# Where the rotary columns of queries and keys are read: from the projection's PSUM bank, or from an fp32 copy that ScalarE makes

## The chip, the cores and the metric

The kernel runs on the 8 cores of one Trainium2 chip, one sequence of the batch on each core. The metric is the device time of the slowest core in microseconds (us), the median of several runs. In the profile, PE is TensorE's matmul, PEld its weight load, DVE is VectorE, ACT is ScalarE, POOL is GpSimd, SP is SyncE.

## The reference

One encoder layer over x (8, 4096, 1024): a mixer, a layer norm, a gated MLP, a layer norm. The change lies in the mixer, where 12 heads of 64 columns are projected and the first 16 columns of each head of the queries and keys are rotated.

```python
def apply_partial_rope(t, positions):
    half = ROPE_DIM // 2                       # 8; ROPE_DIM is 16
    inv_freq = ROPE_THETA ** (-jnp.arange(half, dtype=jnp.float32) / half)
    ang = positions.astype(jnp.float32)[:, None, :, None] * inv_freq
    cos, sin = jnp.cos(ang), jnp.sin(ang)
    tf = t.astype(jnp.float32)
    x1, x2 = tf[..., :half], tf[..., half:ROPE_DIM]
    out = jnp.concatenate([x1 * cos - x2 * sin, x2 * cos + x1 * sin, tf[..., ROPE_DIM:]], axis=-1)
    return out.astype(t.dtype)

def hybrid_mixer(x, positions, w_in, ...):
    q, k, v, c_val, c_gate = jnp.split(x @ w_in, [768, 1536, 2304, 2560], axis=-1)
    q = apply_partial_rope(heads(q), positions)
    k = apply_partial_rope(heads(k), positions)
    # 12 heads of dilated sliding-window attention (three patterns), a conv module beside them
    ...
    return mixed @ w_out
```

## The kernel before

The kernel goes through three stages: a front stage, a fused attention stage and the MLP stage. The projection is done in three passes of two head pairs each, 32 tiles of 128 tokens to a pass, so T counts 96 tiles: the first 32 belong to the front stage, the other 64 are spread between the steps of the attention. For each tile TensorE projects queries and keys into one PSUM bank (QK, 512 columns: 8 heads of 64) and the values into another (VV), and later transposes the rotated tile (TT). ScalarE copies the whole QK bank to bf16, then VectorE multiplies its rotary columns by cosines and sines, reading them from the same bank, and writes the sum over the copy's rotary columns. Banks are handed on in turn, three of them in the front stage (a QK bank goes to the next tile's QK) and two in the attention stage (a QK bank goes to the TT of the tile before). Each engine works in program order, and a turn starts when the one that held its bank has been read.

Of the kernel before, what the change touches and what calls it, by code (L numbers as in the profile page):

```python
# [6 lines left out]
F32 = mybir.dt.float32  # L7
BF16 = mybir.dt.bfloat16
I32 = mybir.dt.int32
ALU = mybir.AluOpType  # L10
AF = mybir.ActivationFunctionType
# [14 lines left out]
def AP(t, off, dims):  # L26
    return bass.AP(t, off, [list(d) for d in dims])
# [220 lines left out]
def build():  # L248
# [27 lines left out]
    with contextlib.ExitStack() as st:  # L276
        def sb(stack, name, shape, dt):
            return stack.enter_context(nc.sbuf_tensor(name, shape, dt))

        def sem(name):  # L280
            return st.enter_context(nc.semaphore(name))
# [5 lines left out]
        ps = st.enter_context(nc.psum_tensor("ps", [128, 4096], F32))  # L287
        psb = ps.bitcast(BF16)

        def bank(b, n=512):  # L290
            return ps[:, b * 512: b * 512 + n]
# [14 lines left out]
        with contextlib.ExitStack() as su:  # L306
            uTb = sb(su, "u_uTb", [128, 2, S + 32], BF16)
            dg = sb(su, "u_dg", [128, 2, 31, 128], BF16)
            sb(su, "u_pad", [128, 256], BF16)
            with contextlib.ExitStack() as sB:  # L310
                cva = [sb(sB, "b_cva%d" % i, [128, 512], F32) for i in range(4)]
                sq = [sb(sB, "b_sq%d" % i, [128, 512], F32) for i in range(2)]
                m2 = sb(sB, "b_m2", [128, 512], F32)
                rstd = sb(sB, "b_rstd", [128, 512], F32)
                cn = [sb(sB, "b_cn%d" % i, [128, 512], F32) for i in range(2)]
                cx = [sb(sB, "b_cx%d" % i, [128, 512], F32) for i in range(2)]
                ce = [sb(sB, "b_ce%d" % i, [128, 512], F32) for i in range(2)]
                co = [sb(sB, "b_co%d" % i, [128, 512], BF16) for i in range(2)]
            winf = sb(su, "p_winf", [128, 8, 768], BF16)
            xs = [sb(su, "p_xs%d" % i, [128, 8, 128], BF16) for i in range(4)]  # L320
            qk = [sb(su, "p_qk%d" % i, [128, 512], BF16) for i in range(2)]
            vt = [sb(su, "p_vt%d" % i, [128, 2, 192], BF16) for i in range(4)]
            qs = [sb(su, "p_qs%d" % i, [128, 4, 512], BF16) for i in range(2)]
            ra = [sb(su, "p_ra%d" % i, [128, 8, 16], F32) for i in range(2)]
            rb = [sb(su, "p_rb%d" % i, [128, 8, 16], F32) for i in range(2)]
            with contextlib.ExitStack() as sa:
                pos_i = sb(sa, "r_pos_i", [128, NT], I32)
                pos_f = sb(sa, "r_pos_f", [128, NT], F32)
                invf = sb(sa, "r_invf", [128, 8], F32)
                th = sb(sa, "r_th", [128, 2, NT, 8], F32)  # L330
                kf = sb(sa, "r_kf", [128, 2, NT, 8], F32)
                ki = sb(sa, "r_ki", [128, 2, NT, 8], I32)
                sn = sb(sa, "r_sn", [128, 2, NT, 8], F32)
                win0 = sb(sa, "a_win0", [128, 8, 1280], BF16)
                xf = [sb(sa, "a_xf%d" % i, [128, D], F32) for i in range(4)]
                xb = [sb(sa, "a_xb%d" % i, [128, D], BF16) for i in range(2)]
                xT = [sb(sa, "a_xT%d" % i, [128, 4, 8, 128], BF16) for i in range(2)]
                sgt = [sb(sa, "a_sg%d" % i, [128, 512], F32) for i in range(2)]
            qt = [sb(su, "c_qt%d" % i, [128, S], BF16) for i in range(2)]
            kt = [sb(su, "c_kt%d" % i, [128, S], BF16) for i in range(2)]  # L340
            v1 = sb(su, "c_v1", [128, 32, 192], BF16)
            v4 = sb(su, "c_v4", [128, 8, 4, 192], BF16)
            v16 = [sb(su, "c_vw%d" % i, [128, 2, 16, 192], BF16) for i in range(2)]
            pt = [sb(su, "c_pt%d" % i, [128, 1024], BF16) for i in range(4)]
            pt16 = [sb(su, "c_pw%d" % i, [128, 16 * 384], BF16) for i in range(2)]
            rd = [sb(su, "c_rd%d" % i, [128, 512], F32) for i in range(2)]
            ms = [sb(su, "c_ms%d" % i, [128, 512], BF16) for i in range(2)]
# [32 lines left out]
        a_cast, a_xtr, a_xev, a_pj, a_cp, a_rp = [sem("a_" + n) for n in ("cast", "xtr", "xev", "pj", "cp", "rp")]  # L380
        a_rot, a_vev, a_qktr, a_qkev = [sem("a_" + n) for n in ("rot", "vev", "qktr", "qkev")]
# [37 lines left out]
        turn_bank, turn_prev = {}, {}  # L419
# [22 lines left out]
        n = 1  # L442
# [11 lines left out]
        def wait_turn(e, a):  # L454

            prev = turn_prev[a]
            if prev is None:
                return
            kind, x = prev
            if kind == "QK":  # L460
                e.wait_ge(a_rot, x + 1)
            elif kind == "VV":
                e.wait_ge(a_vev, x + 1)
            elif kind == "TT":
                e.wait_ge(a_qkev, 2 * x + 2)
            elif kind == "CV":
                e.wait_ge(b_sq, x + 1)
            elif kind == "CM":
                e.wait_ge(b_n1, 2 * x + 2)
            elif kind == "CQ":  # L470
                e.wait_ge(b_var, x + 1)

        def pe_qk(e, T):
            wait_turn(e, ("QK", T))
            if T < 32:
                e.wait_ge(a_xev, T + 1)
            else:
                e.wait_ge(l_xs[T % 4], 16 * ((T - 32) // 4 + 1))
            for dc in range(8):
                if T == 0:  # L480
                    e.wait_ge(l_win[dc], 16)
                if T in (32, 64):
                    e.wait_ge(l_wf[dc], 16 * (T // 32))
                i = e.matmul(bank(turn_bank[("QK", T)]), lhsT=xT[T // 4 % 2][:, T % 4, dc, :] if T < 32 else xs[T % 4][:, dc, :],  # L484
                             rhs=(win0 if T < 32 else winf)[:, dc, 0:512], start=(dc == 0), stop=(dc == 7))
            i.then_inc(a_pj, 1)

        def pe_vv(e, T):
            wait_turn(e, ("VV", T))
            for dc in range(8):  # L490
                i = e.matmul(bank(turn_bank[("VV", T)], 256), lhsT=xT[T // 4 % 2][:, T % 4, dc, :] if T < 32 else xs[T % 4][:, dc, :],  # L491
                             rhs=(win0 if T < 32 else winf)[:, dc, 512:768], start=(dc == 0), stop=(dc == 7))
            i.then_inc(a_pj, 1)

        def pe_tt(e, T):
            wait_turn(e, ("TT", T))
            e.wait_ge(a_rot, T + 1)
            for c in range(4):
                i = e.transpose(out=bank16(turn_bank[("TT", T)], 512)[:, c * 128:(c + 1) * 128],
                                in_=qk[T % 2][:, c * 128:(c + 1) * 128], identity=ident[:])  # L500
            i.then_inc(a_qktr, 1)
# [221 lines left out]
        def act_qk(e, T):  # L723
            e.wait_ge(a_pj, 2 * T + 1)
            if T >= 2:
                e.wait_ge(a_qktr, T - 1)
            e.activation(out=qk[T % 2][:], in_=bank(turn_bank[("QK", T)]), func=AF.Copy).then_inc(a_cp, 1)  # L727

        def act_front(e):
# [39 lines left out]
        def act_fused(e):  # L769
            for kind, x in seq:  # L770
# [9 lines left out]
                elif kind == "L":  # L780
# [8 lines left out]
                    e.activation(out=r_[num, :], in_=r_[num, :], func=AF.Exp, scale=-1.0).then_inc(t_rden, 1)  # L789
                elif kind == "qk":  # L790
                    act_qk(e, x)
                elif kind == "cv":
                    tg, cc = divmod(x, 2)
# [121 lines left out]
            e.wait_ge(c_rope, ROPE_TO_SIN + 4)  # L915

        def dve_rot(e, T):
            tt, o = T % 32, turn_bank[("QK", T)] * 512
            a, b = ra[T % 2], rb[T % 2]

            def pv3(lo, n):
                return AP(ps, o + lo, [[4096, 128], [64, 8], [1, n]])

            def csb(off, n):
                return AP(cs, tt * 32 + off, [[NT * 32, 128], [0, 8], [1, n]])

            e.wait_ge(a_cp, T + 1)
            if T >= 2:
                e.wait_ge(a_rot, T - 1)
            e.tensor_tensor(out=a[:], in0=pv3(0, 16), in1=csb(0, 16), op=ALU.mult)  # L930
            e.tensor_tensor(out=b[:, :, 0:8], in0=pv3(8, 8), in1=csb(16, 8), op=ALU.mult)
            e.tensor_tensor(out=b[:, :, 8:16], in0=pv3(0, 8), in1=csb(24, 8), op=ALU.mult).then_inc(a_rp, 1)
            e.wait_ge(a_rp, T + 1)
            e.tensor_tensor(out=AP(qk[T % 2], 0, [[512, 128], [64, 8], [1, 16]]), in0=a[:], in1=b[:], op=ALU.add).then_inc(a_rot, 1)

        def dve_vv(e, T):
# [156 lines left out]
        n_x1b, n = [], 0  # L1093
# [333 lines left out]
```

## Time and profile before

| what | value |
|---|---|
| time, median of 3 runs | 2160.6 us (2156.82 to 2162.92) |
| the profiled execution's own time | 2166.22 us |
| its span, slowest core (core 1) | 2164.7 us; the cores 2128.0 to 2164.7 us |
| granted TensorE clock, cores 0 to 7 | 0.954 to 0.972 of full speed |
| busy share of the span | PE 89%, PEld 53%, DVE 53%, ACT 40%, POOL 20% |
| chain that ended last, by engine | PE 68%, DVE 9%, issue 8%, ACT 6%, DMA 5% |

The span is that of the slowest core in the one profiled execution, and the shares are averages over all stages. The chain that ended last follows the work back from the last instruction; "issue" is time in which an engine waited for nothing that the profile shows. Matmuls are pipelined, so a busy PE is not PE at its peak. A wait for several semaphores is put down to the one that came last.

### The profile page before, as it was taken

To read this page: it belongs to the slowest core of one execution; us is meant where nothing else is said; L and a number is where in the kernel's file an instruction comes from. 1 tells how busy PE (TensorE), PEld (TensorE's weight loads), DVE (VectorE), ACT (ScalarE), POOL (GpSimd) and SP (SyncE) were. 2 spreads that over 40 slices of the span, in tenths; PEclk is the share of its full clock that TensorE was granted. 3 is DMA by queue.
4 is the path that set the end of the run, shared out by engine and by line. 5 is a ranking of instruction groups with operands and counts; after the bars stand their busy time and mean duration, and the time that the engine had idled before them with its cause. 6 is when DMAs were issued, how large, how long until landed. Compare 5 with 4: busy or idle time off the path is not lost.

```text
span 2164.7 us, 43718 instructions; the slowest of 8 cores (2128.0 to 2164.7 us)
## 1 busy us (share of the span) xinstructions
PE 1923.5 (89%) x15296; PEld 1150.0 (53%) x15296; DVE 1146.9 (53%) x2089; ACT 868.6 (40%) x1245; POOL 424.8 (20%) x745
## 2 busy tenths in 40 slices
PE   5898799698998998883599999999999999999996
PEld 3454466365664655462255555555546555565562
DVE  4454456266654554452365564755646656465552
ACT  3332355365656776672133232332323323233230
POOL 9200310503113040402301202102021020210202
PEclk9999999799999999975699999999999999999998
DMA  8873885955936253236753553535535345353441
GB/s 191 203 208 101 220 163 170 127 168 136 194 105 118 63 69 113 57 68 127 192 165 126 175 174 122 177 131 168 183 122 174 134 158 193 113 177 117 149 141 59
DMA packets 240295, 311.24 MB, mean 144 GB/s; under 512 B 140752, under 2 KB 177744, under 8 KB 238416
## 3 DMA queue, kind: packets, MB, share of 16 engines
q1 hardware_dynamic: 170032, 249.70, 37.6%
q0 software_dynamic: 70048, 58.73, 14.2%
q8 instruction: 128, 2.10, 0.4%
q14 instruction: 87, 0.71, 0.1%
HBM read 261.19 MB, written 83.89 MB: 159 GB/s over the span
## 4 chain that ended last, share of the span: by engine, by line
PE 68%; DVE 9%; issue 8%; ACT 6%; DMA 5%; SPq 2%; POOL 1%; DVEq 0%; ACTq 0%; POOLq 0%
PE ps L718 14%; PE ps L701 10%; PE ps L707 10%; PE ps L484 8%; PE ps L579 5%; PE ps L679 5%; PE ps L636 4%; PE ps L619 2%; PE ps L491 2%; DVE d_tt L1082 2%; DVE d_aT L1041 2%; DVE d_y L1063 2%; PE ps L603 2%; DMA d_mx<-mixTd 2%; PE ps L615 2%
## 5 line engine op out<-in xcount | busy, mean ns | idle before, releaser
L707 PE MATMUL ps<-d_x1T,d_wb 128*128 128x512 bf16 x1408 | 336.0, 380 | 27.1 <-DVE d_aT L1041 27.1
L701 PE MATMUL ps<-d_x1T,d_wb 128*128 128x258 bf16 x2816 | 346.0, 274 | 1.3 <-POOL d_x1T L1207 1.3
L857 ACT ACTIVATE d_tt<-ps,s_pp 128x512 f32<-128x512 f32 x176 | 136.8, 777 | 499.6 <-PE ps L701 499.6
L701 PEld LDWEIGHTS ps<-d_x1T,d_wb 128*128 128x128 bf16 x2816 | 275.2, 98 | 73.2 <-issue 1.5
L718 PE MATMUL ps<-d_wfo_b,d_aT 128*128 128x512 bf16 x1408 | 305.2, 379 | 0.0
L1155 POOL TENSOR_TENSOR c_pw<-c_pw,s_m 128x768 bf16<-128x768 bf16 x72 | 121.5, 1701 | 690.0 <-ACT c_pw L779 689.8
L1082 DVE SCALAR_TENSOR_TENSOR d_tt<-ps,s_pp,d_tt 128x512 f32<-128x512 f32 x176 | 131.9, 749 | 193.5 <-ACT d_tt L857 193.5
L718 PEld LDWEIGHTS ps<-d_wfo_b,d_aT 128*128 128x128 bf16 x1408 | 137.7, 98 | 166.2
L707 PEld LDWEIGHTS ps<-d_x1T,d_wb 128*128 128x128 bf16 x1408 | 131.2, 97 | 171.4 <-issue 34.8
L992 DVE TENSOR_TENSOR c_pt<-c_pt,s_m 128x1024 bf16<-128x1024 bf16 (+1 forms) x192 | 127.9, 666 | 146.9 <-ACT c_pt L779 145.7
L579 PE MATMUL ps<-c_qt,c_kt 64*128 64x64 bf16 (+3 forms) x1992 | 174.0, 229 | 21.2 <-ACT c_pt L779 14.9
L779 ACT ACTIVATE c_pt<-ps 128x1024 bf16<-128x1024 f32 (+1 forms) x192 | 184.2, 989 | 14.6 <-PE ps L579 13.1
L579 PEld LDWEIGHTS ps<-c_qt,c_kt 64*128 64x128 bf16 x1992 | 125.5, 116 | 109.6 <-issue 100.0
L844 ACT ACTIVATE d_junk<-d_y 128x1024 bf16<-128x1024 f32 x64 | 67.2, 1050 | 275.4 <-DVE d_y L1055 275.4
L679 PE MATMUL ps<-d_wout_b,d_mx 128*128 128x512 bf16 x512 | 123.9, 398 | 48.5 <-DMA d_mx<-mixTd 46.4
L484 PE MATMUL ps<-p_winf,p_xs 128*128 128x512 bf16 x512 | 129.0, 394 | 27.2 <-DMA p_winf<-w_in 18.8
L1055 DVE SCALAR_TENSOR_TENSOR d_y<-d_x1r,ps 128x512 f32<-128x512 f32 x64 | 44.0, 688 | 203.0 <-PE ps L718 203.0
L1085 DVE SCALAR_TENSOR_TENSOR d_tt<-ps,s_pp,d_tt 128x512 f32<-128x512 f32 x176 | 132.1, 750 | 18.6
L1183 POOL TENSOR_TENSOR d_stt<-d_stt 128x1 f32<-128x1 f32 x64 | 30.0, 469 | 538.8 <-DVE d_y L1055 538.6
L636 PE MATMUL ps<-u_uTb,u_dg 128*128 128x512 bf16 x496 | 123.8, 393 | 12.6 <-DVE b_cn L1014 12.6
L727 ACT ACTIVATE p_qk<-ps 128x512 bf16<-128x512 f32 x96 | 57.2, 596 | 170.5 <-PE ps L484 169.9
L930 DVE TENSOR_TENSOR p_ra<-ps,s_cs 128x128 f32<-128x128 f32 x96 | 27.8, 289 | 180.5 <-ACT p_qk L727 180.4
(129 smaller groups left out, 2538.1 us busy)
## 6 DMA issues: line engine op xcount, KB each, us to landing
d_wb<-wfis SPq DMA_DIRECT2D x176, 512.0 KB, 4.4
a_xf<-x SPq DMA_DIRECT2D x32, 512.0 KB, 5.9
p_xs<-xTd SPq DMA_DIRECT2D x64, 256.0 KB, 4.6
d_xr<-x SPq DMA_DIRECT2D x32, 512.0 KB, 7.1
x1d<-d_y POOLq DMA_DIRECT2D x32, 512.0 KB, 5.8
d_x1r<-x1d SPq DMA_DIRECT2D x32, 512.0 KB, 4.0
out<-d_y POOLq DMA_DIRECT2D x32, 512.0 KB, 3.9
wfis<-w_fi POOLq DMA_DIRECT2D x44, 256.0 KB, 8.3
```

The lines of the kernel that those rows point to most:

```text
L484: i = e.matmul(bank(turn_bank[("QK", T)]), lhsT=xT[T // 4 % 2][:, T % 4, dc, :] if T < 32 else xs[T % 4][:, dc, :], rhs=(win0 if T < 32 el ...
L579: i = e.matmul(ps[:, o + col: o + col + n], lhsT=k_, rhs=q_, start=True, stop=True)
L636: i = e.matmul(bank(turn_bank[("CV", n)]), lhsT=dg[:, cc, j, :], rhs=uTb[:, cc, tg * 512 + 1 + j: tg * 512 + 513 + j], start=(j == 0), sto ...
L679: i = e.matmul(bank(ring_bank(r)), lhsT=mx[j % 3][:, c, :], rhs=wout_b[:, c, half * 512:(half + 1) * 512], start=(c == 0), stop=(c == 7))
L701: i = e.matmul(bank(2 * (n % 2) + half, 258), lhsT=w[:, dc, 0:128], rhs=x1Ts[:, dc, half * 256: half * 256 + 258], start=(dc == 0), stop=( ...
L707: i = e.matmul(bank(4 + n % 2), lhsT=w[:, dc, 128:256], rhs=x1Ts[:, dc, 1:513], start=(dc == 0), stop=(dc == 7))
L718: i = e.matmul(bank(ring_bank(r)), lhsT=aT[:, c, k * 128:(k + 1) * 128], rhs=wfo_b[:, c, half * 512:(half + 1) * 512], start=(c == 0), sto ...
L779: e.activation(out=p, in_=src, func=AF.Exp, scale=0.125).then_inc(t_exp, 1)
L857: e.activation(out=tt_[n % 3][:], in_=AP(ps, (n % 2) * 1024 + 1, [[4096, 128], [512, 2], [1, 256]]), func=AF.Identity, scale=pp[:, 72 + c ...
L992: e.tensor_tensor(out=p, in0=p, in1=m, op=ALU.mult).then_inc(t_mkD, 1)
L1082: e.scalar_tensor_tensor(out=t_[:], in0=AP(ps, (n % 2) * 1024, [[4096, 128], [512, 2], [1, 256]]), scalar=pp[:, 72 + c * 3: 72 + c * 3 + 1 ...
L1085: e.scalar_tensor_tensor(out=t_[:], in0=AP(ps, (n % 2) * 1024 + 2, [[4096, 128], [512, 2], [1, 256]]), scalar=pp[:, 72 + c * 3 + 2: 72 + c ...
```

## The change

ScalarE makes two copies of each QK bank: first the rotary columns, 8 blocks of 16, in fp32 into a new buffer (`rq`, two of them), then the whole bank in bf16 as before. VectorE's three products read `rq` instead of the bank, and its sum waits for the second copy. The bank is handed on after ScalarE's second copy (`a_cp` at 2x + 2) instead of after VectorE's sum (`a_rot`). `a_cp` counts two for each tile.

```diff
--- before.py
+++ after.py
@@ -321,6 +321,7 @@
             qk = [sb(su, "p_qk%d" % i, [128, 512], BF16) for i in range(2)]
             vt = [sb(su, "p_vt%d" % i, [128, 2, 192], BF16) for i in range(4)]
             qs = [sb(su, "p_qs%d" % i, [128, 4, 512], BF16) for i in range(2)]
+            rq = [sb(su, "p_rq%d" % i, [128, 8, 16], F32) for i in range(2)]
             ra = [sb(su, "p_ra%d" % i, [128, 8, 16], F32) for i in range(2)]
             rb = [sb(su, "p_rb%d" % i, [128, 8, 16], F32) for i in range(2)]
             with contextlib.ExitStack() as sa:
@@ -458,7 +459,7 @@
                 return
             kind, x = prev
             if kind == "QK":
-                e.wait_ge(a_rot, x + 1)
+                e.wait_ge(a_cp, 2 * x + 2)
             elif kind == "VV":
                 e.wait_ge(a_vev, x + 1)
             elif kind == "TT":
@@ -724,6 +725,8 @@
             e.wait_ge(a_pj, 2 * T + 1)
             if T >= 2:
                 e.wait_ge(a_qktr, T - 1)
+                e.wait_ge(a_rot, T - 1)
+            e.activation(out=rq[T % 2][:], in_=AP(ps, turn_bank[("QK", T)] * 512, [[4096, 128], [64, 8], [1, 16]]), func=AF.Copy).then_inc(a_cp, 1)
             e.activation(out=qk[T % 2][:], in_=bank(turn_bank[("QK", T)]), func=AF.Copy).then_inc(a_cp, 1)
 
         def act_front(e):
@@ -915,22 +918,19 @@
             e.wait_ge(c_rope, ROPE_TO_SIN + 4)
 
         def dve_rot(e, T):
-            tt, o = T % 32, turn_bank[("QK", T)] * 512
-            a, b = ra[T % 2], rb[T % 2]
-
-            def pv3(lo, n):
-                return AP(ps, o + lo, [[4096, 128], [64, 8], [1, n]])
+            tt, q_, a, b = T % 32, rq[T % 2], ra[T % 2], rb[T % 2]
 
             def csb(off, n):
                 return AP(cs, tt * 32 + off, [[NT * 32, 128], [0, 8], [1, n]])
 
-            e.wait_ge(a_cp, T + 1)
+            e.wait_ge(a_cp, 2 * T + 1)
             if T >= 2:
                 e.wait_ge(a_rot, T - 1)
-            e.tensor_tensor(out=a[:], in0=pv3(0, 16), in1=csb(0, 16), op=ALU.mult)
-            e.tensor_tensor(out=b[:, :, 0:8], in0=pv3(8, 8), in1=csb(16, 8), op=ALU.mult)
-            e.tensor_tensor(out=b[:, :, 8:16], in0=pv3(0, 8), in1=csb(24, 8), op=ALU.mult).then_inc(a_rp, 1)
+            e.tensor_tensor(out=a[:], in0=q_[:], in1=csb(0, 16), op=ALU.mult)
+            e.tensor_tensor(out=b[:, :, 0:8], in0=q_[:, :, 8:16], in1=csb(16, 8), op=ALU.mult)
+            e.tensor_tensor(out=b[:, :, 8:16], in0=q_[:, :, 0:8], in1=csb(24, 8), op=ALU.mult).then_inc(a_rp, 1)
             e.wait_ge(a_rp, T + 1)
+            e.wait_ge(a_cp, 2 * T + 2)
             e.tensor_tensor(out=AP(qk[T % 2], 0, [[512, 128], [64, 8], [1, 16]]), in0=a[:], in1=b[:], op=ALU.add).then_inc(a_rot, 1)
 
         def dve_vv(e, T):
```

## Rows read from the trace of the kernel before

**Rows 1.** Chain of waits, core 1, 150 to 190 us: start us, us, what.
```profile
151.21 0.61 ACT p_qk L727
...
151.98 0.29 DVE p_ra L930
...
152.63 0.30 DVE p_qk L934
152.94 0.24 issue
```

**Rows 2.** TensorE's waits, whole span: us in total, times, longest us.
```profile
PE ps L499 <- DVE p_qk L934: 27.8, 32, 2.1
...
PE ps L484 <- DVE p_qk L934: 14.7, 22, 1.7
```

**Rows 3.** Costliest groups of the page: ScalarE's copy, and its exponentials.
```profile
L779 ACT ACTIVATE c_pt<-ps 128x1024 bf16<-128x1024 f32 (+1 forms) x192 | 184.2, 989 | 14.6 <-PE ps L579 13.1
...
L727 ACT ACTIVATE p_qk<-ps 128x512 bf16<-128x512 f32 x96 | 57.2, 596 | 170.5 <-PE ps L484 169.9
```

## The prediction

> Where the change acts, TensorE sets the pace: it works through tiles of tokens and stops only where a bank of queries and keys is still held. In the first stage each tile's projection of queries and keys lands in the same bank as that of the tile before, so the next one starts when ScalarE's copy and then VectorE's rotation are through: 0.61 us of copy, from 151.98 to 152.93 us of rotation, 0.24 us of issue [rows 1]. In the attention stage the transposes meet the same release through the bank of the projection before them. Together TensorE waited 14.7 us in 22 matmuls of the projection and 27.8 us in 32 transposes for it, 0.67 and 0.87 us each [rows 2].
>
> The change takes the rotation (about 1.0 us with its gaps) out of that release and puts one more copy into it. The copy of 512 columns takes 596 ns on average, one of up to 1024 takes 989 [rows 3]; 128 columns should take about 0.3 us, an estimate from these rows. The bank is thus free some 0.7 us earlier. In the first stage that covers the whole wait, since other work of TensorE already fills the rest: 14.7 us off. Of the transposes' waits, 32 times 0.7 gives 22 us off. That is 37 us at most. ScalarE gains 96 times 0.3, 29 us of work; it is busy for 40% of the span and in the attention stage about half of the time, so most of that is hidden, but the copies stand between the exponentials that the scores wait for. I let a third come back as later waits: 25 us net, 2136 us.
>
> The strongest way to no gain: each of the 64 copies in the attention stage delays an exponential by 0.3 us, 19 us in all, the next wait takes the rest of the removed ones, and the time ends at 2164 us.
>
> I predict 2136 us, range 2120 to 2153 us; chances: faster 0.87, same 0.08, slower 0.05.

## The result and the profile after

The changed kernel takes 2153.8 us (median of 9 runs) against 2161.3 us for the kernel before on the same chip; the ratio is 0.9961 (95% interval 0.9944 to 0.9977), so 0.39% faster, about 8 us. The forecast was 2136 us, 25 us less than before, with a range of 2120 to 2153 us: the measured time lies 18 us above it and just outside the range. Runs in which one half of the chip was disturbed are left out of all ratios here, and where a series had many of them its time is given by the runs compared.

The first stage does what was forecast. Part of the chain of waits after, on core 4, from the same stretch as [rows 1]:

```profile
157.72 1.67 PE ps L485 x7
159.39 0.87 PE ps L492 x8
160.27 0.45 PE ps L514 x8
160.71 0.22 PE ps L500 x4
160.94 1.73 PE ps L485 x8
```

From one projection of queries and keys (L485) to the next there is only TensorE's own work: the values, the transposes of x, the transposes of the rotated tile. The links through ScalarE and VectorE of [rows 1] are gone, and issue has fallen to 1.9% of these 40 us.

TensorE's waits after, whole span, core 4, against [rows 2] (us in total, times, longest us):

```profile
PE ps L485 <- DVE p_vt L940: 25.5, 25, 3.6
...
PE ps L485 <- DMA p_xs<-xTd: 7.0, 2, 5.2
...
PE ps L500 <- ACT p_qk L730: 4.2, 7, 1.1
...
PE ps L485 <- ACT p_qk L730: 0.4, 1, 0.4
```

The two waits of [rows 2], 27.8 us in the transposes and 14.7 us in the projection, are down to 4.2 and 0.4 us, now for ScalarE's copy. But the projection now waits 25.5 us for `p_vt`, VectorE's emptying of the bank of the values. Before, on core 1, that row read:

```profile
PE ps L484 <- DVE p_vt L940: 4.2, 8, 1.0
```

Where it comes from shows in the timeline of the changed kernel in the attention stage, on core 4 (start us, us, engine, line; in brackets the idle time before and what ended it):

```profile
467.16 0.59 ACT L730 ACTIVATE p_qk<-ps 128x512 bf16<-128x512 f32 x1
...
467.44 0.29 DVE L929 TENSOR_TENSOR p_ra<-p_rq,s_cs 128x128 f32<-128x128 f32 x1 [2.76 <-ACT p_rq L729]
...
468.16 0.38 PE L500 MATMUL ps<-s_ident,p_qk 128*128 128x128 bf16 x4
468.17 0.29 DVE L934 TENSOR_TENSOR p_qk<-p_ra,p_rb 128x128 bf16<-128x128 f32 x1 [0.17 <-DVE p_rb L931]
468.49 0.42 DVE L940 CAST p_vt<-ps 128x256 bf16<-128x256 f32 x1
...
469.39 1.67 PE L485 MATMUL ps<-p_winf,p_xs 128*128 128x512 bf16 x7 [0.84 <-DVE p_vt L940]
```

The transposes (L500) pass while the rotation is still running; that is the change at work. But the next thing in TensorE's order is the projection of the next tile, whose bank held the values of this one. VectorE empties it (L940) only behind the rotation (L929 to L934), so TensorE stands for 0.84 us there instead.

By stretches, as means of the eight cores of one profiled execution each (worked out from each core's views: from the start to the front stage's last matmul, to the first scores, to the last transpose of a rotated tile, to the first matmul of the MLP stage, to the end), in us. The names of the experiments are explained below.

| kernel | front | to first scores | attention, to last transpose | to MLP | MLP |
|---|---|---|---|---|---|
| before | 208.9 | 29.7 | 381.6 | 386.5 | 1144.2 |
| after | 193.5 | 24.9 | 385.6 | 387.6 | 1142.7 |
| front stage only | 191.5 | 30.0 | 379.6 | 385.8 | 1143.5 |
| attention stage only | 207.3 | 24.8 | 387.6 | 388.0 | 1143.7 |
| values first | 191.8 | 24.4 | 383.0 | 387.1 | 1142.8 |
| no second copy | 190.6 | 25.2 | 392.8 | 388.0 | 1145.1 |
| rotation last | 191.4 | 24.1 | 367.7 | 389.6 | 1143.5 |

The five kernels that share the changed front stage differ there by up to 3 us (190.6 to 193.5), so a difference of that size between two lines shows nothing by itself.

TensorE's waits within the attention stretch, the same means, in us:

| kernel | transposes, for the rotation | transposes, for ScalarE's copy | projection, for the values' bank | values' projection, for the transposes' bank | projection, for the load of x |
|---|---|---|---|---|---|
| before | 20.9 | 0 | 4.5 | 0 | 0.5 |
| after | 0 | 2.5 | 22.2 | 0 | 5.7 |
| front stage only | 20.1 | 0 | 5.0 | 0 | 0.1 |
| attention stage only | 0 | 2.5 | 22.6 | 0 | 5.2 |
| values first | 2.5 | 2.5 | 6.9 | 13.2 | 6.4 |
| no second copy | 0 | 2.0 | 26.6 | 0 | 6.1 |
| rotation last | 6.8 | 2.6 | 7.2 | 0 | 5.2 |

The table leaves out the projection's wait for the load of its weights: 14.1 to 15.4 us in the first four kernels, 12.0 with values first, 16.2 with no second copy, 11.0 with rotation last.

The front stage is 15 us shorter after and the attention stretch 4 us longer. The profiled execution of before took 2166.2 us, 5 us over its median, and that of after 2151.7 us, 2 us under it, so the sums of the first two lines, 17 us apart, overstate the gain.

### The profile page after: what moved, and what is told of

Same layout as the page of the kernel before. It is cut to its first block, busy times and chain, and to the rows that moved or that the text cites. A ratio compares the mean times of both kernels' runs of the same rounds, so it can differ in the third digit from the quotient of the medians.

```text
span 2149.8 us, 43790 instructions; the slowest of 8 cores (2113.6 to 2149.8 us)
## 1 busy us (share of the span) xinstructions
PE 1896.2 (88%) x15082; PEld 1146.9 (53%) x15296; DVE 1156.6 (54%) x2089; ACT 884.2 (41%) x1341; POOL 423.0 (20%) x745
## 4 chain that ended last, share of the span: by engine, by line
PE 68%; DVE 9%; issue 9%; ACT 6%; DMA 5%; SPq 2%; POOL 1%; DVEq 0%; ACTq 0%; POOLq 0%
PE ps L719 14%; PE ps L702 10%; PE ps L708 10%; PE ps L485 7%; PE ps L580 5%; PE ps L680 5%; PE ps L637 4%; PE ps L492 3%; PE ps L620 2%; DVE d_tt L1082 2%; DVE d_y L1063 2%; DVE d_aT L1041 2%; ACT c_pt L782 2%; PE ps L604 1%; PE ps L616 1%
## 5 line engine op out<-in xcount | busy, mean ns | idle before, releaser
L708 PE MATMUL ps<-d_x1T,d_wb 128*128 128x512 bf16 x1332 | 326.1, 381 | 31.7 <-DVE d_aT L1041 27.1
L782 ACT ACTIVATE c_pt<-ps 128x1024 bf16<-128x1024 f32 (+1 forms) x192 | 184.6, 992 | 13.2 <-PE ps L580 11.4
L485 PE MATMUL ps<-p_winf,p_xs 128*128 128x512 bf16 x464 | 120.2, 400 | 58.9 <-DVE p_vt L940 25.5
L637 PE MATMUL ps<-u_uTb,u_dg 128*128 128x512 bf16 x462 | 114.5, 387 | 15.3 <-DVE b_cn L1014 13.2
L1041 DVE TENSOR_TENSOR d_aT<-ps,d_ss 128x512 bf16<-128x512 f32 x176 | 119.7, 680 | 3.2 <-ACT d_ss L837 3.2
L929 DVE TENSOR_TENSOR p_ra<-p_rq,s_cs 128x128 f32<-128x128 f32 x96 | 33.8, 352 | 153.9 <-ACT p_rq L729 151.1
```

The lines of the kernel that those rows point to most:

```text
L637: i = e.matmul(bank(turn_bank[("CV", n)]), lhsT=dg[:, cc, j, :], rhs=uTb[:, cc, tg * 512 + 1 + j: tg * 512 + 513 + j], start=(j == 0), sto ...
L708: i = e.matmul(bank(4 + n % 2), lhsT=w[:, dc, 128:256], rhs=x1Ts[:, dc, 1:513], start=(dc == 0), stop=(dc == 7))
L782: e.activation(out=p, in_=src, func=AF.Exp, scale=0.125).then_inc(t_exp, 1)
L1041: e.tensor_tensor(out=aT[:, n % NFC, :], in0=bank(4 + n % 2), in1=ss[n % 2][:], op=ALU.mult).then_inc(d_e6, 1)
```

## The experiments

Theory M (moved wait): all the gain is the front stage's; in the attention stage TensorE's wait for VectorE only changed its place. Rivals: the attention stage did gain and the front's gain was lost later (R), or the added copies on ScalarE ate the gain there (C).

### The change in one stage alone

```diff
+        def new(T):
+            return T < 32          # front stage only; T >= 32 for the attention stage only
...
-                e.wait_ge(a_cp, 2 * x + 2)
+                if new(x):
+                    e.wait_ge(a_cp, cp_no(x))
+                else:
+                    e.wait_ge(a_rot, x + 1)
```

Only the release is shown here. Copy, rotation and release are each as in the changed kernel where `new(T)` holds and as before elsewhere; `cp_no` counts the copies.

> The change is kept for the 32 tiles of the front stage and undone for the 64 of the attention stage (one copy, rotation read from the bank, bank released by the rotation). Theory M (moved wait): in the attention stage the change only swaps TensorE's wait for the rotation at the transposes (20.9 us as a mean of the cores before) for a wait at the next projection for the bank of the values, which VectorE empties behind the rotation (4.5 before, 22.2 after); all of the gain is the front stage's. So 2148 to 2156 us, with the transposes' wait back at about 20 us and the wait for the values back at about 5. Theory R (the attention stage did gain, and the front's gain was given back): 2158 us or more. If instead the extra copies in the attention stage cost time, this kernel is faster than the whole change, 2140 to 2147 us.

Measured: ratio 0.9937 (0.9922 to 0.9952), 2143.5 to 2147.2 us in the runs compared, with 2160.4 us before. The kernel is faster than the whole change, and all three times lie below M's 2148 to 2156 us, in or at the edge of the 2140 to 2147 us forecast for copies that cost time (C). The waits came back as M had it. The slowest core's:

```profile
PE ps L509 <- DVE p_qk L967: 29.9, 30, 3.8
...
PE ps L494 <- DVE p_vt L973: 6.1, 9, 1.2
```

The transposes (L509 here) wait for the rotation again, the projection (L494) hardly for the values.

> The change is undone for the 32 tiles of the front stage and kept for the 64 of the attention stage. Theory M: nothing is gained, 2157 to 2164 us, with about 20 us of waits for the bank of the values in place of about 20 us at the transposes, and the front stage ends as before, at about 209 us. Theory R: 2150 to 2155 us. If the extra copies cost more than the earlier release gives: 2165 us or more.

Measured: ratio 1.0027 (1.0013 to 1.0041), 2166 us: a little slower than before, where theory M had no difference; the time lies above M's 2157 to 2164 us, where 2165 us or more was forecast for copies that cost too much (C). So M accounts for the waits but not for this loss, and whether C does is asked of the next run. On its slowest core:

```profile
PE ps L494 <- DVE p_vt L973: 23.1, 27, 3.6
...
PE ps L494 <- DVE p_qk L967: 13.1, 21, 1.0
```

The front's wait (13.1 us) is back, and the wait for the values is there without it. R falls. The two halves multiply to 0.9937 * 1.0027 = 0.9964, the whole change measured 0.9961: the two halves account for it.

### No added copy

```diff
-            e.tensor_tensor(out=a[:], in0=q_[:], in1=csb(0, 16), op=ALU.mult)      # q_ is the fp32 copy
+            e.tensor_tensor(out=a[:], in0=qc(0, 16), in1=csb(0, 16), op=ALU.mult)  # qc: columns of the bf16 copy
```

The other two products change alike, and in the attention stage ScalarE's fp32 copy is left out.

> The front stage as in the whole change. In the attention stage ScalarE makes only the bf16 copy of the bank, VectorE rotates in place from that copy, and the bank is released after that one copy: no added copy (the rotation of these 64 tiles starts from values rounded to bf16, which is the part of the computation that differs). Theory M: the rotation still stands ahead of the emptying of the values, so the wait for the values stays at 15 to 25 us, and the time is within 4 us of the whole change, 2148 to 2157 us. Rival C: 64 copies of 0.28 us, 18 us of ScalarE's work, were what ate the gain, and the time is 2132 to 2142 us.

Measured: ratio 0.9963 (0.9949 to 0.9977), 2150.4 to 2153.3 us in the runs compared: the same as the whole change, where C had 2132 to 2142 us. C falls as the main cause. It is not shown to be nothing: the rotation now starts after a copy of 0.6 us instead of 0.28, the wait for the values is 4.4 us longer (26.6 against 22.2 us as a mean of the cores), and a saving of that size on ScalarE could hide behind it. Its slowest core:

```profile
PE ps L494 <- DVE p_vt L971: 28.0, 24, 3.5
```

### The order on VectorE

```diff
-                elif kind == "qk":
-                    dve_rot(e, x)
-                elif kind == "vv":
-                    dve_vv(e, x)
+                elif kind in ("qk", "vv"):
+                    if kind == "vv":
+                        dve_vv(e, x)
+                    half.add((kind, x))
+                    if ("qk", x) in half and ("vv", x) in half:
+                        dve_rot(e, x)
```

> The whole change, and VectorE empties the bank of the values of a tile before it rotates the queries and keys of that tile (attention stage only). The rotated tile is wanted only one tile later. Theory M: the wait of the projection for the bank of the values falls from 22 to under 8 us, the stretch from the first scores to the last transpose (386 us as a mean of the cores) shortens by 12 to 18 us, and the time is 2134 to 2142 us. Rival C (the added copies on ScalarE hold up the attention stage): the wait for the values falls, but waits for exponentials take its place, and the time stays at 2149 to 2156 us.

Measured: ratio 0.9921 (0.9903 to 0.994), median 2141.8 us. The wait for the values fell to 6.9 us and the time lies in M's range of 2134 to 2142 us, but the stretch shortened by 2.6 us, not 12 to 18. M's size was missed. The one profiled execution does not account for all of the gain either: the time is some 9 us under the whole change (0.9921 against 0.9961). The wait that came up was not C's (for exponentials):

```profile
PE ps L492 <- DVE p_qs L951: 13.2, 7, 3.4
```

The values' projection (L492) waits for `p_qs`, the emptying of the transposes' bank, which VectorE now does behind the rotation. The wait had moved a second time, along the same engine. The next run puts the rotation behind that emptying too:

```diff
+                    for T in (x, x + 1):
+                        if (("qk", T) in half and ("vv", T) in half and ("rot", T) not in half
+                                and (T % 32 == 0 or ("tt", T - 1) in half)):
+                            half.add(("rot", T))
+                            dve_rot(e, T)
```

> The whole change, and in the attention stage VectorE rotates a tile only after it has emptied the bank of that tile's values and the bank of the transposes of the tile before; the rotated tile is wanted by the transposes one tile later. With the emptying of the values alone put first, the wait of the projection for the values fell from 22.2 to 6.9 us, but 13.2 us came up at the values' projection for the bank of the transposes, which VectorE then emptied behind the rotation; from the first scores to the last transpose it took 383.0 us (385.6 with the change alone). Theory M (what VectorE does ahead of an emptying is what TensorE waits for): both waits together fall from 20 to under 10 us, the stretch takes 367 to 376 us, and the time is 2126 to 2136 us. Rival (the stage is held by something other than the order on VectorE, and a third wait takes their place): the stretch stays at 380 us or more and the time at 2138 to 2146 us.

Measured: ratio 0.9892 (0.9874 to 0.991), 2133.1 us with 2156.9 us before on that chip. The attention stretch is 367.7 us, 18 us less than with the change alone and 14 us less than before. Time and stretch lie in M's ranges. On its slowest core:

```profile
PE ps L485 <- DVE p_vt L940: 7.0, 9, 1.2
PE ps L500 <- DVE p_qk L934: 6.8, 4, 2.2
```

No row of the values' projection is left. With the rotation out of the way of both emptyings the attention stage does gain: 23 us are gained in all (0.9892), 13.6 of which the front stage alone gives, so some 10 us are left for the attention stage, about half of the 22 forecast. Of the 18 us against the change alone, the wait for the values gave 15 and the transposes' wait for the rotation took 7 back; 3 us are a shorter wait for the load of weights and 4.5 us are TensorE's own busy time (335.0 to 330.5 us, at a granted clock of 0.960 instead of 0.951 in the stretch, means of the cores).

## Why the prediction was wrong

The forecast was that some 37 us of TensorE's waits for VectorE's rotation would go and a third of that come back, 25 us in all. The measured 8 us are the sum of two parts. With the change in the front stage alone the kernel took 0.9937 of the time before (13.6 us less at 2160 us); with the change in the attention stage alone, 1.0027 (5.8 us more). The main cause of the small gain: in the attention stage the change only moved TensorE's wait for VectorE from the transposes (20.9 us before, 0 after, as means of the cores) to the next projection (4.5 us before, 22.2 after).

- **The front stage, 14.7 us off: right.** The projection of queries and keys waited there for VectorE's rotation, and TensorE had other work for all the time that ScalarE's two copies take. The wait fell from 14.7 us (one core's whole span; 13.0 of it in the front stage, and one wait of 1.7 just behind) to 0.4, and the change in that stage alone gave 13.6 us.
- **The size of the added copy, 0.3 us: right.** It takes 277 ns in the median:

```profile
L729 ACT ACTIVATE p_rq<-ps x96: 259/277/285, 27.8 to 614.0; 128x128 f32<-128x128 f32 x96
```

- **The attention stage, 32 transposes times 0.7 us, 22 us off: the step that failed.** The transposes' wait for the rotation went (27.8 us over the whole span of one core; 4.2 us are left, for ScalarE's copy), but the forecast took it as saved time. It did not ask what TensorE meets next: the projection of the next tile, whose bank held the values. VectorE empties that bank, in program order, behind the rotation. Before, TensorE spent that time waiting at the transposes, and the emptying was nearly done when it came to the projection (4.5 us of waits as a mean of the cores, 22.2 after). So the rotation still released TensorE, through a bank that the diff doesn't touch. The Trainium skill (PSUM — Partial Sum Buffer, section Engine vs sequencer instructions) says that the queues of ScalarE, VectorE and GpSimd are strictly first in, first out; the trace agrees: the emptying at 468.49 us follows the rotation, whose last operation starts at 468.17.
- **That this is the cause, and not the order's bystander:** with the change kept and VectorE's rotation put behind the emptying of both the values' and the transposes' bank, the stretch from the first scores to the last transpose fell from 385.6 to 367.7 us (381.6 before the change) and the time to 0.9892 of before. With the emptying of the values alone put ahead of the rotation, a wait of 13.2 us came up for the transposes' bank, that stretch took 383.0 us and the time was 0.9921 of before.
- **The allowance of a third, 12 us, for later waits: mis-sized, and its reason was not the main one.** It was laid to ScalarE's copies between the exponentials. TensorE's waits for the large exponentials in the same stretch rose only from 0.6 to 2.0 us, and a kernel without the added copies there took the same time as the whole change (0.9963 against 0.9961). As its rotation started after the longer copy and the values' bank was waited for 4.4 us longer, a smaller cost of the copies is not ruled out. The forecast's way to no gain, by the same copies, was priced at 2164 us; its own terms, all of the removed waits back, give about 2161.
- **A gain before the first scores, 5 us, that went again.** The first tiles of the second pass, projected just before the first scores, run 5 us faster with the change (24.9 against 29.7 us), and the projection then waits 5.7 us for the load of x instead of 0.5. Both appear together in every kernel with the change in the attention stage, and in none without. That the one brings the other is likely, but no run isolates it. The forecast had no such term.
- **Open: why the attention stage's part costs 5.8 us rather than nothing.** The trace has a candidate that the moved wait alone is not: over a quarter of the new wait lies behind rotations that had themselves become longer. On core 4 the two longest waits for the values' bank, 3.6 us each of 25.5 in all, follow rotations that took 3.6 us longer than usual while GpSimd was at work, as told below. No run takes this away by itself. The mean granted clock over the runs compared was also lower: 0.9594 with the change in that stage alone, 0.9580 in both stages, 0.9618 before and 0.9615 with the front alone. TensorE's own busy time in the profiled executions was 1913.8 us as a mean of the cores with the change in the attention stage alone, 1908.9 before; but most of that difference, 3.6 us, lies between the last transpose and the MLP stage, where the code is the same, and the mean spans of these two executions differ by under 1 us. No run isolates what lowered the clock, so this was not settled.

## What to carry to other kernels

When a release is moved from one engine to another, follow the waiting engine to its next wait and ask which engine ends that one, and behind what in that engine's order; if it is the same work, the wait only changes its place. In this kernel the work that VectorE did between being fed and emptying a bank belonged behind the emptying, since its result was wanted only a tile later: with that order the time was 0.9892 of before instead of 0.9961. Making the change in one stage at a time showed that a gain of 13.6 us was hiding a loss of 5.8.

## What the hardware showed that was not expected

Reading the rotary columns from SBUF made VectorE's products no shorter, and sometimes much longer. Before, from the bank (L930, on core 1, with the sum, L934), and after, from the copy (L929, on core 4), as min/median/max in ns:

```profile
L930 DVE TENSOR_TENSOR p_ra<-ps,s_cs x96: 278/291/294, 27.3 to 623.7; 128x128 f32<-128x128 f32 x96
...
L934 DVE TENSOR_TENSOR p_qk<-p_ra,p_rb x96: 291/292/1711, 28.0 to 624.4; 128x128 bf16<-128x128 f32 x96
```

```profile
L929 DVE TENSOR_TENSOR p_ra<-p_rq,s_cs x96: 279/292/2455, 28.1 to 614.8; 128x128 f32<-128x128 f32 x96
```

In the kernel before, the one operation of the rotation that has both operands in SBUF, the sum, was long at times, up to 1.71 us on core 1; afterwards the products are too. The timeline after, on core 4, where one of the longest lies:

```profile
364.00 3.23 POOL L1155 TENSOR_TENSOR c_pw<-c_pw,s_m 128x768 bf16<-128x768 bf16 x2 [4.13 <-ACT c_pw L782]
...
367.18 0.83 POOL L1160 DMA_DIRECT2D wfis<-w_fi  x1
367.37 2.46 DVE L929 TENSOR_TENSOR p_ra<-p_rq,s_cs 128x128 f32<-128x128 f32 x1 [2.27 <-ACT p_rq L729]
...
367.99 3.46 POOL L1155 TENSOR_TENSOR c_pw<-c_pw,s_m 128x768 bf16<-128x768 bf16 x2
...
369.75 0.21 DVE L930 TENSOR_TENSOR p_rb<-p_rq,s_cs 128x64 f32<-128x64 f32 x1
369.89 1.65 DVE L931 TENSOR_TENSOR p_rb<-p_rq,s_cs 128x64 f32<-128x64 f32 x1
...
371.92 0.42 DVE L940 CAST p_vt<-ps 128x256 bf16<-128x256 f32 x1
...
372.58 1.86 PE L485 MATMUL ps<-p_winf,p_xs 128*128 128x512 bf16 x4 [3.59 <-DVE p_vt L940]
```

A product that takes 0.29 us elsewhere takes 2.46 here, and it ends 0.16 us behind the first of GpSimd's two multiplications of its masks (367.99 to 369.67 us). Another that takes 0.22 us in the median takes 1.65 and ends behind the second. The emptying of the values' bank comes only then, and TensorE's projection stands for 3.59 us. In the whole attention stretch the rotation's operations on core 4 took some 11 us more than their usual lengths, against some 3 us before the change.

The Trainium skill (SBUF — State Buffer, section SBUF: two separate sides) says that a VectorE operation with two SBUF inputs and a GpSimd operation that reads SBUF exclude each other on a shared pair of ports, and that whichever starts first holds it for its whole instruction. The long products agree with the first part: now that both of their operands lie in SBUF, they last until GpSimd's multiplication is through, while the slowest one that read PSUM took 294 ns. With the second part this product agrees only in part: by its record it starts at 367.37, ahead of the multiplication, while GpSimd is still issuing a transfer (L1160, 367.18 to 368.01), and what held it until the multiplication began no run shows. Another does start inside a multiplication, and ends soon after that one's end at 227.88:

```profile
226.25 4.87 POOL L1155 TENSOR_TENSOR c_pw<-c_pw,s_m 128x768 bf16<-128x768 bf16 x3 [160.31 <-ACT c_pw L782]
...
227.13 0.90 DVE L929 TENSOR_TENSOR p_ra<-p_rq,s_cs 128x128 f32<-128x128 f32 x1 [2.53 <-ACT p_rq L729]
```
